# A wider pitch in memory for the rows of two weight tensors, in a DMA-fed transformer layer on eight cores

**Profiler page.** The page is one execution under the profiler, slowest core; times in us unless marked ns, Lnnn a source line. Parts: engine busy times, 40 slices in busy tenths (PEclk is TensorE's granted clock), DMA queues, the critical chain, the costliest instruction groups (busy, mean ns, idle before and its releaser), DMA issues. The chain is left out here.

```text
span 395.0 us, 4540 instructions; the slowest of 8 cores (390.9 to 395.0 us)
## 1 busy us (share of the span) xinstructions
PE 289.3 (73%) x1657; PEld 111.7 (28%) x1657; DVE 186.4 (47%) x521; ACT 72.5 (18%) x197; POOL 75.5 (19%) x94
## 2 busy tenths in 40 slices
PE   1899779999999744738464468688879977585655
PEld 0355437446232201213223322233222212110001
DVE  1470034250002302372878879999988965500001
ACT  1400223212102000002003142243223332100000
POOL 2000020000003000000231227233226763250000
PEclk9999968899899976765686555555558995556558
DMA  7999999999999999999999999999999999999994
GB/s 207 324 337 340 339 332 352 337 351 331 348 337 348 334 322 345 350 345 343 330 301 321 348 331 347 348 335 334 343 314 335 349 328 345 340 328 341 334 307 159
DMA packets 15886, 129.73 MB, mean 328 GB/s; under 512 B 2367, under 2 KB 3007, under 8 KB 4035
## 3 DMA queue, kind: packets, MB, share of 16 engines
q1 hardware_dynamic: 6048, 65.93, 49.3%
q0 software_dynamic: 9520, 63.35, 47.6%
q10 hardware_dynamic: 296, 0.16, 0.2%
HBM read 132.93 MB, written 0.26 MB: 337 GB/s over the span
## 5 line engine op out<-in xcount | busy, mean ns | idle before, releaser
L795 DVE CUSTOM_DVE_ANT_0 ring<-ring,psum 128x1024 f32<-128x1024 f32 x56 | 66.0, 1217 | 16.3 <-DMA ring<-in_peer_u,idx 14.3
L1143 PE MATMUL psum<-xt,ht 96*128 96x512 bf16 x128 | 56.8, 548 | 16.6 <-DVE dot L795 14.7
L1214 PE MATMUL psum<-ring,ht 128*32 128x512 f32 x200 | 41.2, 909 | 15.9 <-DMA ring<-in_peer_v,idx_v 15.9
L421 POOL DMA_INDIRECT ring<-in_peer_u,idx x28 | 26.5, 945 | 116.0 <-DVE idx L818 66.0
L881 PE MATMUL psum<-ring,xt 128*32 128x256 f32 x256 | 24.4, 539 | 15.3 <-DMA ring<-in_w_pq 15.3
L1035 PE MATMUL psum<-ring,ht 128*128 128x512 f32 x64 | 32.9, 638 | 0.0
L418 POOL DMA_INDIRECT ring<-in_peer_v,idx_v x25 | 24.8, 993 | 23.9 <-DVE dot L795 12.9
L1143 PEld LDWEIGHTS psum<-xt,ht 96*128 96x128 bf16 x128 | 9.1, 111 | 59.4 <-DVE dot L795 51.8
L881 PE MATMUL psum<-ring,mixt 128*32 128x512 f32 x128 | 18.1, 710 | 7.6 <-DMA ring<-in_w_out 7.6
L913 PE MATMUL psum<-ring,ht 128*128 128x320 f32 x64 | 23.2, 488 | 0.0
L533 ACT ACTIVATE dot_act<-dot 128x1 f32<-128x1 f32 x32 | 9.4, 294 | 67.4 <-DVE dot L795 67.4
(11 more groups left out here) (253 smaller groups left out, 334.2 us busy)
## 6 DMA issues: line engine op xcount, KB each, us to landing
ring<-in_w_z SPq DMA_DIRECT2D x8, 2048.0 KB, 29.2
ring<-in_w_out SPq DMA_DIRECT2D x8, 2048.0 KB, 16.6
ring<-in_w_pq SPq DMA_DIRECT2D x7, 2048.0 KB, 40.6
ring<-in_w_lat SPq DMA_DIRECT2D x4, 1664.0 KB, 22.5
ring<-in_w_uq SPq DMA_DIRECT2D x4, 768.0 KB, 32.6
xt<-in_xt SPq DMA_DIRECT2D x2, 1024.0 KB, 11.7
ring<-in_w_ukv SPq DMA_DIRECT2D x2, 1024.0 KB, 36.1
ring<-in_w_pq SPq DMA_DIRECT2D x2, 1024.0 KB, 39.7
```

The source lines that it names most:

```text
L421: G.indirect_dma_start(home(G0 + g), None, d["peer_u"], bass.IndirectOffsetOnAxis(idx[:, half, pair:pair + 1], 0)).then_inc(rows_in[g % HO ...
L795: V.tensor_tensor_reduce(home(use)[:, cs], home(use)[:, cs], psum[:, 4 + 2 * a:6 + 2 * a, :].rearrange("p b n -> p (b n)"), 1.0, 0.0, ALU. ...
L1143: ins = MM(bank[4 + j], pick_row[0:PARTS * T, n % PAIRS].rearrange("p a n -> p (a n)"), x_rows[0:PARTS * T, QC * j:QC * (j + 1)], start=Tr ...
L1214: ins = MM(psum[T * j:T * (j + 1), 2, :], coefs[:, n, :], w[:, :, j, :], start=n == 0, stop=n == TILES - 3)
```

**Old kernel.**

| | before |
|---|---|
| time of the three runs | 396.85, 397.03, 397.54 us |
| time of the profiled execution | 396.86 us |
| its span, slowest core | 395.0 us (cores 390.9 to 395.0) |
| TensorE busy | 289.3 us, 73% |
| VectorE busy | 186.4 us, 47% |
| DMA moved | 129.73 MB in 15886 packets, mean 328 GB/s |
| HBM read | 132.93 MB |

**Task.**

```python
h = rmsnorm(x, norm_mix_g)
proj = h @ w_in                                  # 2048 x (2048 + 512 + 256 + 64)
z_a, c_q, c_kv, k_rope = jnp.split(proj, SPLIT_POINTS, axis=-1)
out_a = gmlp_mixer(z_a, ...)
# inside mla_mixer:
q = (rmsnorm(c_q, qnorm_g) @ w_uq)               # 512 x 1536
kv = (rmsnorm(c_kv, kvnorm_g) @ w_ukv)           # 256 x 2048
# attention over chunks of 64, then
x = x + jnp.concatenate([out_a, out_b], axis=-1) @ w_out
x = x + peer_ffn(rmsnorm(x, norm_ffn_g), w_q, subkeys, u_tab, v_tab)
# peer_ffn: for each token and head the 16 best of 16384 experts, rows of u_tab and v_tab
```

**Change tried.** Both tensors are laid out by the host before the launch. Each row of the latent weights, 3328 float32 or 13 KB, is followed by zeros up to 4096 float32, 16 KB; each row of the query up-projection, 1536 float32 or 6 KB, by zeros up to 2048, 8 KB. The loads take only the front of each row, the same bytes as before, to the same places in SBUF.

```diff
-                sp.dma_start(ring[:, at:at + 2, :].rearrange("p s n -> p (s n)")[:, 0:4 * LAT], d["w_lat"][n // 2]).then_inc(slot_in[at], 16)
+                sp.dma_start(ring[:, at:at + 2, :].rearrange("p s n -> p (s n)")[:, 0:4 * LAT], d["w_lat"][n // 2][:, 0:4 * LAT]).then_inc(slot_in[at], 16)
             for n in range(N_UQ):
-                load(UQ0 + n, d["w_uq"][n], HEADS * QK)
+                load(UQ0 + n, d["w_uq"][n][:, 0:HEADS * QK], HEADS * QK)
...
+    def widened(w, n):
+        return np.pad(w, ((0, 0), (0, 0), (0, n - w.shape[2])))
+
...
-        "w_lat": np.ascontiguousarray(two(w_in[0][:, 2 * GW:], LAT).reshape(-1, 2, P, 2 * LAT).transpose(0, 2, 1, 3)).reshape(-1, P, 4 * LAT),
+        "w_lat": widened(np.ascontiguousarray(two(w_in[0][:, 2 * GW:], LAT).reshape(-1, 2, P, 2 * LAT).transpose(0, 2, 1, 3)).reshape(-1, P, 4 * LAT), 2 * D),
         "w_z": pairs(np.ascontiguousarray(w_in[0][:, :2 * GW])),
-        "w_uq": mla_w_uq[0].reshape(N_UQ, P, HEADS * QK),
+        "w_uq": widened(mla_w_uq[0].reshape(N_UQ, P, HEADS * QK), D),
```

**Predicted.** The prediction took the DMA engines to bound the kernel end to end. A rate change of 0 +- 0.6 us on 29 us of loads, plus address reshuffling of a tenth or two of a per cent, gave 396.8 us, range 395.2 to 398.3.

**After the run.** Change in run time: +0.51%.

The changed kernel took 399.38 us (median of 23 runs) beside 398.12 us for the kernel before in the same 23 rounds: the two medians are 1.26 us apart. The ratio is 1.0051, 95% interval 1.0032 to 1.0070, so it is slower by about 2.0 us (1.3 to 2.8). That is the ratio of the means, 399.71 and 397.68 us, which leave out one slow run of the changed kernel, 404.93 us, in which one die ran at a lower clock than the other; the medians alone would give 1.0032, the low end of the interval. The first three of the 23 runs of the kernel before are those with the median of 397.03 us; over all of them it read 1.1 us higher. Against 397.03 us the ratio gives 399.05 us, above the range of the prediction, and the low end of the interval 398.30 us, its upper edge.

A forecast was written before the change was run, and what follows sets the result against it.

The forecast's parts named there:

- What bounds the kernel: Whole kernel: DMA engines bound it end to end, at 9 tenths or more in all 40 slices but first and last.
- What the change moves: Loads of both tensors, 9.96 MB: no byte, packet or wait removed; only the rate at which HBM serves the rows is left.
- the term of the rate: Loads of both tensors, about 29 us at 340 GB/s: rate change of 0 +- 2%, or 0 +- 0.6 us.
- The slower case: Equal pitches make engines of all eight cores meet in the same HBM parts: 398.5 us; slower by over 0.2%, chance 0.20.
- the opposite case: Unaligned pitch slows 5 to 15 us; the new one gives back 1.8 us: 395.2 us; faster by over 0.2%, chance 0.28.

**Why the prediction was wrong.**

The prediction was 396.8 us, no change, in a range of 395.2 to 398.3. The kernel took 399.38 us (median), and the ratio to the kernel before measured beside it is 1.0051 (1.0032 to 1.0070), a loss of about 2.0 us.

**The main cause.** Rows of 13 KB spaced at 16 KB, and rows of 6 KB at 8 KB, are read more slowly from HBM than the same rows dense. In the first 12 MB that costs 2.5 us, and the ten first weight transfers are through 3.0 us later (49.3 in place of 46.3 us from the first packet of the input). Dense rows in tensors of the widened size, each block starting where the change puts it, landed at 46.7 us, with 294 in place of 253 GB/s in 5 to 15 us. So it is the spacing, not the size or the place of the tensors. With the latent weights alone widened the delay was 1.8 us, with the query up-projection alone 1.0 us. This is shown for the loading of the first weights. That undoing it gives the 2.0 us of the whole kernel back rests on the traces, not on the times: dense rows at the same starts took 1.0008 times the kernel before (0.9992 to 1.0025), but under a lower granted clock, at which the changed kernel, on another chip, measured only 1.0030 (1.0003 to 1.0058), and these intervals overlap.

**What bounds the kernel** was read rightly for the granted clock of the first traces: the DMA engines are full from end to end (9 tenths in every slice but the first and last), so a rate lost early is paid late. A delay of 2.2 us at 30 MB was still 1.7 us at the end. At a lower granted clock it does not hold everywhere, as told below.

**What the change moves** was read rightly as well: no byte, packet or wait, only the rate. Both traces have 15886 packets and 129.73 MB.

**The step that failed** is the term of the rate. The prediction put it at 0 +- 2% of 29 us, because rows of before at pitches of 13, 6, 8 and 16 KB all passed at 336 to 345 GB/s. Those rows are all dense: in each of them the next row begins where the last one ends. No row of before had a gap, so they said nothing about 13 KB in every 16. (The stretch of 27 to 36 us was also not of 6 KB rows alone: before the change they begin at 29.5 us and the last latent row ends at 32.4.) The dense 16 KB rows go on at 768 ns a packet after the change (766 before), while the 6 KB packets went from 279 to 319 ns, 14%. Over the 9.96 MB of both tensors the loss of 2.5 to 3.0 us is 9 to 10% of the 29 us, not 2%.

**The slower case** was named among the rivals: rows of equal pitch that make the engines of the eight cores meet in the same parts of HBM, at 398.5 us, and slower by over 0.2% got a chance of 0.20. That its price of about 1.8 us comes near the measured 2.0 us is luck: it was taken over from the opposite case, where it stood for a slow start repaired, and no row on spaced rows entered it. It also lay outside the range, which ended at 398.3. The opposite case, that a rounder pitch would repair the slow start of 280 GB/s in 5 to 15 us, made the faster side the likelier one (0.28). It did not come about: over the eight cores that stretch ran at 291 GB/s before, at 253 with the rows at 16 KB, and at 298 and 291 with the rows at 17 and 32 KB, so no wider pitch that was tried removes the slow start.

**What the runs say of the mechanism.** With larger gaps but pitches of 17 KB and 9 KB the delay was 0.4 us in place of 3.0, so neither the gaps nor the strided source make the bulk of it. Dense rows of 16 KB, whose pitch is a power of two without a gap, kept their time. Of the pitches tried it is a gap and a power of two together that cost: 16 and 8 KB, and also 32 and 16 KB with 2.3 us. The Trainium skill, page "DMA: Bandwidth & Descriptors", section "Latency and other measured facts", tells of the same family: copies with a row pitch at a large power of two lose rate, a few KB more of pitch bring it back, and the reason given, that streams in lock step fall on the same HBM channels, is called an inference there. The cure agrees with this case (1 KB more than 16 KB: 253 to 298 GB/s in 5 to 15 us). The pitches measured there run from 512 KB to 8 MB; here a pitch of 8 KB already cost 40 ns per 6 KB packet, and one of 16 KB 38 GB/s in 5 to 15 us. That the streams meet in HBM was not shown: no trace here tells which part of HBM a packet was read from. Nor does a run part this from a second reading, that a gap at the same place of every 16 KB leaves the same part unread and loads the rest more. Why the first latent rows kept their rate at 32 KB (291 GB/s in 5 to 15 us) stays open, the more so as the last of them still landed 3.2 us late.

**How much reaches the end** goes with the granted clock of TensorE. In the first traces it was 0.95 to 0.99 in 80 to 120 us (mean of the eight cores), and the DMA engines stayed full. In the six other traces it was 0.71 to 0.76 on each core in 100 to 120 us, TensorE got through fewer matmuls, the DMA share fell to 0.74 to 0.83 (mean of the eight cores), and with the latent weights alone widened a delay of 1.3 us at 30 MB became 0.5 at 36 MB. There the whole change measured 1.0030 (1.0003 to 1.0058), beside 1.0051 (1.0032 to 1.0070) at the clock of the first traces. The two intervals overlap, so it is not shown that the ratios differ at all; what the traces show is that the early delay shrinks where the clock is low.

**What to carry to other kernels.**

Where a kernel is bound by its DMA engines, keep the rows of a weight dense in HBM; do not round their pitch up to a power of two. If a gap is needed, do not let it fill the row up to a power of two: pitches of 17 and 9 KB cost 0.4 us here where 16 and 8 KB cost 3.0, and no other pitch outside the powers of two was tried. Look for such a cost in the landing times and in the GB/s by stretch (5 to 15 us: 253 in place of 291 GB/s), and not in the busy share of the DMA engines, which stayed at 9 tenths. And when other tensors serve as evidence that a layout is harmless, ask whether they have the feature that the change adds: here they had the pitch, but not the gap.

**What was not expected of the hardware.**

The cost of the 6 KB rows lies in a tail. Their median packet took 234 ns in both kernels, and the share of packets over twice that rose from 8% to 15%. In the latent rows it depends on the position as well as on the pitch: of their packets, taken in order of time, the first and third 128 took 782 and 703 ns on average at 16 KB pitch (704 and 620 dense), and the second and fourth were shorter than dense, 590 and 592 ns (642 and 630 dense). The same pattern came back when the changed kernel was traced once more (779, 591, 704 and 578 ns). The packets' own growth, 18 ns for each of 512 latent packets and 40 ns for each of 512 of 6 KB, over 16 engines, makes 1.9 us of the 3.0; the rest was not traced to single packets.
